# Value products of the running sequences: which operand is stationary, and where the sum is kept

**Profile.** One profiled execution on the slowest core, in us unless ns is written; L12 is line 12 of the kernel. 1 busy time (PEld: TensorE's weight loads), 2 busy tenths in 40 slices (PEclk: granted clock), 3 DMA queues, 4 the chain that ended last, 5 costly groups with the idle time before them and its releaser, 6 DMA issues. The chain is left out here.

```text
span 2431.0 us, 37753 instructions
## 1 busy us (share of the span) xinstructions
PE 2178.0 (90%) x12940; PEld 1926.8 (79%) x12940; DVE 1433.5 (59%) x2447; ACT 862.5 (35%) x1321; POOL 331.6 (14%) x151
## 2 busy tenths in 40 slices
PE   4997999999999999998999969789999999999986
PEld 3896777777777777777777747689999999999985
DVE  6002766767677676776768763364555554655645
ACT  4112454453544535445454452221222121222213
POOL 4122000000000000000001030031222211222210
PEclk9998998998989999999999979899999999999998
DMA  3333121031220302103021032211111111111104
GB/s 114 97 87 97 35 59 58 23 82 30 61 60 23 81 27 69 54 22 87 18 77 48 23 102 80 77 44 35 52 43 43 52 35 35 52 43 43 52 17 155
DMA packets 159829, 139.13 MB, mean 57 GB/s; under 512 B 19381, under 2 KB 147446, under 8 KB 159668
## 3 DMA queue, kind: packets, MB, share of 16 engines
q1 hardware_dynamic: 159694, 137.32, 19.1%
HBM read 119.86 MB, written 17.68 MB: 57 GB/s over the span
## 5 line engine op out<-in xcount | busy, mean ns | idle before, releaser
L87 PE MATMUL d_p_up<-n_hi,d_w_hi 128*128 128x350 f32 x1056 | 343.0, 325 | 14.0 <-POOL d_w_lo L1488 7.7
L87 PE MATMUL d_p_up<-n_hi,d_w_lo 128*128 128x350 f32 x1056 | 342.8, 325 | 0.0
L87 PE MATMUL d_p_up<-n_lo,d_w_hi 128*128 128x350 f32 x1056 | 342.5, 324 | 0.0
L1635 DVE TENSOR_TENSOR mix<-mix,d_p_down 128x350 f32<-128x350 f32 x264 | 137.3, 520 | 320.9 <-PE d_p_down L1682 320.9
L87 PE MATMUL b_p_proj<-n_hi,b_w_hi 128*128 128x350 f32 x768 | 294.8, 384 | 0.0
L1114 PE MATMUL b_p_av<-b_w_t,b_v_in 128*64 128x128 f32 (+2 forms) x1440 | 229.7, 291 | 36.1 <-DVE b_w_t L900 21.0
L87 PE MATMUL b_p_proj<-n_lo,b_w_hi 128*128 128x350 f32 x768 | 259.0, 337 | 0.0
L87 PE MATMUL b_p_proj<-n_hi,b_w_lo 128*128 128x350 f32 x768 | 258.9, 337 | 0.0
L1532 ACT ACTIVATE d_up<-d_p_up 128x350 f32<-128x350 f32 x132 | 60.8, 462 | 499.6 <-PE d_p_up L87 499.6
L797 POOL TENSOR_TENSOR b_w_lo<-w_raw,b_w_hi 128x1024 fp32r<-128x1024 f32 x33 | 84.2, 2553 | 1073.4 <-ACT b_w_hi L813 1073.4
L1114 PEld LDWEIGHTS b_p_av<-b_w_t,b_v_in 128*64 128x64 f32 (+1 forms) x1440 | 154.7, 140 | 94.1 <-issue 31.7
(11 more groups left out here) (241 smaller groups left out, 4429.5 us busy)
## 6 DMA issues: line engine op xcount, KB each, us to landing
w_raw<-in_w_in SPq DMA_DIRECT2D x45, 512.0 KB, 4.1
w_raw<-in_w_up SPq DMA_DIRECT2D x45, 512.0 KB, 3.9
b_page<-in_cache_k SPq DMA_DIRECT2D x128, 128.0 KB, 2.1
b_page<-in_cache_v SPq DMA_DIRECT2D x128, 128.0 KB, 2.0
w_raw<-in_w_down SPq DMA_DIRECT2D x22, 512.0 KB, 3.3
b_q_in<-q_scr SPq DMA_DIRECT2D x16, 264.1 KB
q_scr<-a_q_stage SPq DMA_DIRECT2D x16, 260.0 KB, 3.4
mix<-in_x_prompt SPq DMA_DIRECT2D x8, 512.0 KB, 7.0
```

The source lines that it names most:

```text
L87: last = pe.matmul(out, w[:, k, :], x[:, k, col:col + CW], start=(k == 0 and w is w_hi and x is x_hi), stop=(k == KT - 1 and w is w_lo))
L1635: dve.tensor_tensor(to, to, p_down[:, n % 4, 0:CW], ALU.add).then_inc(down_out, 1)
```

**Timings so far.**

| | us |
|---|---|
| median of 3 runs | 2435.86 (2435.39 to 2441.03) |
| span of the profiled execution | 2431.0 |
| TensorE products (PE) busy | 2178.0 (90%) |
| TensorE weight loads (PEld) busy | 1926.8 (79%) |
| VectorE (DVE) busy | 1433.5 (59%) |
| ScalarE (ACT) busy | 862.5 (35%) |
| GpSimd (POOL) busy | 331.6 (14%) |

**Reference program.**

```python
def attend_sample(q, k, v, bias, past_k, past_v):
    ...
    z = z + bias.astype(jnp.float32)[None, :, :, None, None]
    q_pos = p + jnp.arange(s)
    k_pos = jnp.arange(p + s)
    mask = k_pos[None, :] < q_pos[:, None]
    w = stick_breaking_weights(z, mask)
    out = (jnp.einsum('bhgqs,bshd->bqhgd', w[..., :p], past_v.astype(jnp.float32))
           + jnp.einsum('bhgqs,bshd->bqhgd', w[..., p:], v.astype(jnp.float32)))
    return out.reshape(b, s, D_ATTN).astype(q.dtype)
```

**Modification.** The weights of the 16 heads at one page (32 columns, of which the last 16 are zero) become stationary, and the whole page, 256 channels wide, moves. Page m writes to the 32 output partitions of column group m % 4, and PSUM adds up the four pages of each group over the eight slots, so VectorE's additions go. At the end of the turn VectorE copies the 128x256 sum, and eight small products with a selection matrix `pick` add the four groups and pick each head's 64 channels out of it; TensorE's next turn begins after them. In the last slot the running sequence's piece is moved ahead of the projection. The diff, cut to its core:

```diff
-        zd = sb("b_zd", [P, HEADS, PAGES])
+        zd_wide = sb("b_zd", [P, 2 * HEADS, PAGES])
+        zd = zd_wide[:, 0:HEADS, :]
...
-        vacc = sb("b_vacc", [P, 2, 8])
+        vacc = sb("b_vacc", [P, KVH * HD])
+        pick = sb("b_pick", [P, HEADS])
...
-        p_vd = p_kt[:, 0:16].rearrange("p (a h) -> p a h", a=2)
+        p_vd = p_kt[:, 0:KVH * HD]
+        p_pick = p_kt[:, KVH * HD:KVH * HD + KT]
...
+                for n in range(4):
+                    dve.tensor_copy(pick[32 * n:32 * (n + 1), :],
+                                    g.ident[32 * n:32 * (n + 1), 32 * n:32 * n + HEADS]).then_inc(picks, 1)
...
-                    if s >= 12:
-                        dve.wait_ge(page_used, nth(i, 16, s - 4, 2))
-                        if s == 12:
-                            dve.tensor_copy(vacc[:, :, :], p_vd).then_inc(vd_added, 1)
-                        else:
-                            dve.tensor_tensor(vacc[:, :, :], vacc[:, :, :], p_vd, ALU.add).then_inc(vd_added, 1)
-                        dve.wait_ge(vd_added, nth(i, 8, s - 12, 1))
+                    if s == 19:
+                        dve.wait_ge(page_used, nth(i, 16, 15, 2))
+                        dve.tensor_copy(vacc[:, :], p_vd).then_inc(vd_copied, 1)
 
                 def decode_values_out(i):
 
-                    for pair in range(2):
-                        for half in range(2):
-                            for odd in range(2):
-                                t0 = 4 * pair + 2 * half
-                                last = dve.tensor_copy(g.att_dec[HD * odd:HD * (odd + 1), t0:t0 + 2, bass.ds(i, 1)],
-                                                vacc[HD * half:HD * (half + 1), pair,
-                                                     4 * half + odd:4 * half + odd + 3:2].unsqueeze(2))
+                    dve.wait_ge(vd_picked, nth(i, 1, 0))
+                    for odd in range(2):
+                        rows = slice(HD * odd, HD * (odd + 1))
+                        last = dve.tensor_copy(g.att_dec[rows, :, bass.ds(i, 1)],
+                                               p_pick[rows, :].unsqueeze(2))
                     last.then_inc(att_out, 1)
...
-                            pe.wait_ge(vd_added, nth(i, 8, -1, 1))
+                            pe.wait_ge(att_out, nth(i, 1, -1, 1))
...
-                        else:
-                            pe.wait_ge(vd_added, nth(i, 8, j - 1, 1))
                         pe.wait_ge(page_arr[j % 2], 32 * nth(i, 8, 4 + j // 2))
-                        for pair in range(2):
-                            for n in range(2):
-                                last = pe.matmul(p_vd[:, pair, :], page[:, j % 2, n, P * pair:P * (pair + 1)],
-                                                 zd[:, 8 * pair:8 * (pair + 1), 2 * j + n], start=(n == 0),
-                                                 stop=(n == 1))
+                        for n in range(2):
+                            m = 2 * j + n
+                            group = slice(32 * (m % 4), 32 * (m % 4 + 1))
+                            last = pe.matmul(p_vd[group, :], zd_wide[:, :, m], page[:, j % 2, n, :],
+                                             start=(m < 4), stop=(m >= PAGES - 4))
                         last.then_inc(page_used, 1)
+
+                def decode_values(i):
+
+                    pe.wait_ge(vd_copied, nth(i, 1, 0))
+                    for kv in range(KVH):
+                        for odd in range(2):
+                            last = pe.matmul(p_pick[HD * odd:HD * (odd + 1), 2 * kv:2 * kv + 2],
+                                             vacc[:, HD * kv:HD * (kv + 1)],
+                                             pick[:, 4 * kv + odd:4 * kv + odd + 3:2], start=True, stop=True)
+                    last.then_inc(vd_picked, 1)
...
+                        if s == SLOTS + LAG - 1:
+                            decode(i, s)
                         for n in range(3):
                             for piece in PLACES[s][n]:
                                 project_piece(i, *piece)
-                            if n == 0:
+                            if n == 0 and s < SLOTS + LAG - 1:
                                 decode(i, s)
...
+                    decode_values(i)
```

More of the change, by code:

```diff
@@ L713, in phase_mix @@
         wd_ready = sem("b_wd_ready")
-        vd_added = sem("b_vd_added")
+        vd_copied = sem("b_vd_copied")
+        vd_picked = sem("b_vd_picked")
+        picks = sem("b_picks")
         att_out = sem("b_att_out")
@@ L789, in _ @@
                 for n, (part, value) in enumerate(((gate_w[:, :, :], 0.0), (k_in[HD:HD + 1, :], 1.0),
-                                                   (xc[:, LAST:COLS], 0.0), (zd[:, :, :], 0.0),
+                                                   (xc[:, LAST:COLS], 0.0), (zd_wide[:, :, :], 0.0),
                                                    (spd[:, :, PAGES:PAGES + 1], 0.0))):
@@ L880, in _ @@
                 for s, n in ((z_copied, 2), (summed, 2), (arg_ready, 1), (wt_out, 1), (av_out, 1),
-                             (vd_added, 1)):
+                             (att_out, 1)):
                     dve.sem_inc(s, n)
@@ L974, in decode @@
                         dve.tensor_tensor(zd[:, :, :], zd[:, :, :], p_td, ALU.subtract).then_inc(argd_ready, 1)
-                    if s >= 12:
-                        dve.wait_ge(page_used, nth(i, 16, s - 4, 2))
-                        if s == 12:
-                            dve.tensor_copy(vacc[:, :, :], p_vd).then_inc(vd_added, 1)
-                        else:
-                            dve.tensor_tensor(vacc[:, :, :], vacc[:, :, :], p_vd, ALU.add).then_inc(vd_added, 1)
-                        dve.wait_ge(vd_added, nth(i, 8, s - 12, 1))
-                def decode_values_out(i):
-                    for pair in range(2):
-                        for half in range(2):
-                            for odd in range(2):
-                                t0 = 4 * pair + 2 * half
-                                last = dve.tensor_copy(g.att_dec[HD * odd:HD * (odd + 1), t0:t0 + 2, bass.ds(i, 1)],
-                                                vacc[HD * half:HD * (half + 1), pair,
-                                                     4 * half + odd:4 * half + odd + 3:2].unsqueeze(2))
+                    if s == 19:
+                        dve.wait_ge(page_used, nth(i, 16, 15, 2))
+                        dve.tensor_copy(vacc[:, :], p_vd).then_inc(vd_copied, 1)
+                def decode_values_out(i):
+                    dve.wait_ge(vd_picked, nth(i, 1, 0))
[3 more added lines that the diff above has]
+                                               p_pick[rows, :].unsqueeze(2))
                     last.then_inc(att_out, 1)
-                    dve.wait_ge(att_out, nth(i, 1, 0))
+                    dve.wait_ge(att_out, nth(i, 1, 0, 1))
                 def slots(i, first):
@@ L1180, in project_piece @@
                         last.then_inc(proj_done, 1)
+                pe.wait_ge(picks, 4)
                 with pe.Fori(0, KT, 1) as i:
```

**Predicted.** TensorE was taken to set the pace in the mixing loop's turns. Saving 0.8 us in slots against 2.0 to 2.9 us at the end, over 8 turns, gave 10 to 17 us more, partly absorbed: 2447 us, range 2430 to 2461.

**Effect.** Change in run time: +0.64%.

The changed kernel took 2452.31 us (median of five executions, 2444.11 to 2460.09) against 2435.86 us before: a ratio of 1.0064, with a 95% interval of 1.0039 to 1.0089. It is slower, by about 16 us.

What follows compares the result with a forecast made beforehand.

Steps and rivals of the forecast that it cites:

- the end of a turn: After TensorE's last product of a turn: waiting for VectorE's copies and issuing sixteen small records adds 2.0 to 2.9 us.
- The gain in the slots: In the value slots: four records of 256 columns replace eight, saving 0.1 us per slot, 0.8 us per turn.
- The overlap of column groups: In a value slot: four records take 0.86 us one after another, about 0.65 us if neighbouring groups overlap by one record.
- The net: Over each of 8 turns: slots and end together add 1.2 to 2.1 us, 10 to 17 us in all.
- the small products cost 0.08 to 0.136 us a record: At the end of a turn: price of each of sixteen small records, by the 8 records in 1.09 us.
- VectorE's two copies: At the end of a turn: TensorE's jump must also wait for copying p_av, 0.29 us, and 128x256, about 0.40 us.
- the idle time between two turns: Before the next turn's scores: TensorE's 3.83 us idle is the loop's jump, starting only after the last product is issued.
- some of the cost being absorbed early in the next turn: Early in the next turn: waits there absorb some of the 10 to 17 us; no separate size given.
- The strongest way to a faster kernel: Idle 3.83 us beside the new work, groups fully overlapping: slots save 0.2 us or more, end free, 2423 us; faster 0.13.

Runs made afterwards that it cites:

- the changed kernel's first profile: The first profiled execution of the changed kernel, nothing else edited, the longest of its five executions; span 2458.3 us.
- the changed kernel's last four executions: The changed kernel run again with no edit, to be compared with other variants on one chip; 2449.76 us, ratio 1.0051 to the kernel before.

**Why the prediction was right in direction and near in size.**

The prediction was 2447 us, slower, with a range of 2430 to 2461; measured were 2452.31 us. What the trace shows of its steps:

- **The main cause: the end of a turn got longer than the slots got shorter.** The forecast was 2.0 to 2.9 us more at the end of a turn, because TensorE must wait there for VectorE's copy of the sum and then issue eight small products before its next turn. The end is counted from the last product of the prompt's values to the next turn's first product of scores. Measured were 2.24 us in the mean of six turns (from 3.92 to 6.16 us), and 2.38 us in a second execution (6.30). With that end put alone on the old kernel it grew to 6.30 us as well, and the time by 9 us. With the wait and the small products left out of the changed kernel, which then leaves the running sequences' attention out of its output, the end took 4.52 us, which makes 13 us in eight turns; the time fell from 2449.76 to 2420.35 us on one chip, under the old kernel's 2436, but the rest of that fall, some 16 us, lies in the part of a turn that isn't changed (below).
- **The gain in the slots.** The forecast was 0.8 us a turn, 0.1 us a slot. Measured: 0.93 us a turn (45.73 to 44.80 us). The overlap of column groups was left open between none (0.86 us for the four records of a slot) and one record (0.65 us). It was full: the records of two groups start in pairs, 7 ns apart, and the four take 0.58 us, against 1.01 us when all pages are sent to one column group, where they start 0.22 to 0.27 us after one another. The Trainium skill's page "TensorEngine Tiling (Array Packing)", under Key Properties, says that different tiles can load weights and multiply in parallel; the 0.58 against 1.01 us agree. The same section says that changing the tiling mode drains the engine; the 0.22 us in which the weight loader idles ahead of the 32-column weights fit that, though the trace doesn't name a cause.
- **The net.** Forecast 1.2 to 2.1 us a turn, 10 to 17 us in all. Slots and end together come to 1.31 us a turn in one execution and 1.44 us in another, 10.5 to 11.5 us in eight turns. That is about two thirds of the measured 16 us.
- **The step that failed: that the small products cost 0.08 to 0.136 us a record.** Sixteen of them took 0.63 us, 0.039 us each, and issuing them four times 2.03 us, 0.032 us each. The upper rate was taken from products with 128 moving columns, and these have two; no row shows the lower one. So this term was 0.65 to 1.55 us too large. The end came out in the range all the same because two other terms were too small, and so its size is in part luck: TensorE idled 0.84 to 0.95 us for VectorE's two copies, for which 0.69 us was forecast, and the idle time behind the small products grew by some 0.6 us, for which nothing was forecast.
- **The step that failed: that the idle time between two turns, 3.83 us at the end of the old kernel's first turn, simply comes behind the new work, like the jump of a loop.** It does come behind (4.08 us after it), but it is no fixed sum. Over the seven ends of turns in each trace it is 3.31 to 3.83 us in the old kernel, 4.08 to 4.22 us in the changed one, 3.36 to 4.59 us with the wait and the small products left out, 3.09 to 3.54 us behind the small products issued four times, and 3.20 to 3.75 us behind a copy made four times. Of 1.40 us of added products the end kept 0.40 to 0.54 us. What TensorE does in that time, the jump or the fetching of its code, isn't shown by any run.
- **What the prediction left out: the clock in the part of the turn that isn't changed.** It counted on some of the cost being absorbed early in the next turn. But the part of a turn from its first product of scores to its first value product of the running sequence, in which the diff changes no work, took 99.00 us a turn in one execution of the changed kernel and 102.65 us in another, on either side of the 100.42 us before. The longer one belongs to the execution of 2460.09 us, the shorter to that of 2432.63 us. TensorE's products there are the same, at a mean granted clock of 0.87 in one turn of the first and 0.91 in one of the second. In eight turns that is 29 us between two executions of one program, and the whole times differ by 27.5 us. Over 48 turns of eight traces the length of this part follows the time that the clock is at its lower level in it (13.4 to 26.1 us, 0.46 us of length for each, correlation 0.98). So of the 16 us by which the median lies over before about 11 us are slots and end, and the rest, some 5 us, is put down to the clock, as the only stretch that moved besides; the execution of the median itself was not traced. The same term can hide the cause: with the small products issued four times the end of the turn was longer still, and the kernel took 2438 us, the same as before (ratio 1.0003, interval 0.9991 to 1.0015), since the unchanged part took 98.66 us.

The strongest way to a faster kernel that the prediction named, the idle time running alongside the new work, did not come about, although the column groups did overlap fully, as it wanted: the end grew by 2.24 us, and the slots gained 0.12 us each, not 0.2.

What stays open is what sets how long TensorE's clock is at its lower level in a turn. Not the 32-column products alone: they are in executions whose unchanged part takes 99.00 and 102.65 us. Not idle time at the end of the turn alone: with VectorE's copy made four times, which adds 1.4 us of it, the unchanged part took 98.50 us. Both kernels whose end was stretched have turns of 150.1 us and ten executions within 7 us; the changed kernel has turns of 150.1 us in one profiled execution and of 153.6 us in the other. The traces hold one hint. In ten of the 48 turns, the six of the changed kernel's first profile among them, the clock is low for 25.4 to 26.1 us of the unchanged part, in all others for 20.4 us or less. In each of the ten it fell, while TensorE was idle, 1.25 to 1.92 us ahead of the turn's first product of scores, and in none of the others did it fall within these bounds. So the moment at which the clock falls, as seen from the turn, goes with the pattern; no run moved that moment alone, so a cause is not shown. Whether the length of the turn, or the place of something in it, sets the moment was not separated.

**What to carry to other kernels.**

A reduction that is moved from many small steps inside a loop to one step at its end has to be priced at the loop's end: if the engine that sets the pace must wait there for another one, a saving of 0.12 us in each of eight slots is lost to an end that is 2.2 us longer. Cut a turn at fixed instructions and compare the stretches, the untouched ones too: a total that moved by 0.6% may hold a cost of 11 us and a clock that moves it by 29 us, and a variant with more work may come out faster for no reason that lies in the work. Where the same program's executions differ by more than the effect, the stretches are the measurement and the total is not.

**What the runs showed of the hardware that was not expected.**

- Fp32 products with 32 stationary columns and 256 moving ones, in neighbouring column groups, run beside each other: their records start in pairs, 7 ns apart, and four take 0.58 us, against 1.01 us in one group.
- Records of fp32 products with 64 stationary and two moving columns, alternating between two column groups, were issued every 0.032 to 0.039 us, a third of the 0.11 us of a record with 128 stationary and eight moving columns.
- Two executions of one program, 2432.63 and 2460.09 us, differ almost only in where TensorE's clock is low (their value slots agree to 0.01 us a turn, their ends to 0.14 us): in the same 20 us of the turn 101 records of products at a mean clock of 0.78, or 86 at 0.67. In these two the pattern comes back turn after turn; with all pages sent to one column group it changed between turns of one execution, 98.34 us of the unchanged part in one turn and 102.74 us in the next.
- The changed kernel with 1.4 us of products, or 1.4 us of waiting, added to the end of each turn came out 12 to 13 us under the median of the changed kernel's nine executions (2450.36 us), with executions within 7 us instead of 28 us. They ran on other chips than the changed kernel's last four executions; the kernel before took 2436 to 2437 us on all three chips, but the changed kernel was not run beside these two.
